# Gate and up by the seven-product block scheme, part sums carried between PSUM banks, the weight blocks' sums on GpSimd

## The chip, the cores and the metric

The kernel runs on the 8 cores of one Trainium2 chip. Each core takes half of one batch row: 2,056 tokens: the two halves overlap by 16, and the second half's first 16 outputs are dropped. There is no traffic between the cores. The metric is the device time in microseconds of the slowest core.

## The reference

One layer: a SwiGLU block, a token-mixing block, a second SwiGLU block, a final norm. Width 1024, hidden width 2816.

```python
def swiglu(h, w_gate, w_up, w_down):
    return (jax.nn.silu(h @ w_gate) * (h @ w_up)) @ w_down

x = x + 0.5 * swiglu(rms_norm(x, norm_ffn1), ffn1_w_gate, ffn1_w_up, ffn1_w_down)
h = rms_norm(x, norm_mix)
v, gate_b, gate_c, u = split(h @ w_in)              # 512 columns each
y_a = gate_b * causal_depthwise_conv(gate_c * v, conv_w)
y_b = grouped(trailing_mean(u) - u, pool_w) * pool_scale
x = x + concat(y_a, y_b) @ w_out
x = x + 0.5 * swiglu(rms_norm(x, norm_ffn2), ffn2_w_gate, ffn2_w_up, ffn2_w_down)
return rms_norm(x, norm_final)
```

## The kernel before

All activations lie transposed: channels on the 128 partitions, tokens along the free dimension. A core's 2,056 tokens are five tiles A to E of 512, 512, 512, 264 and 256 columns, in two groups: (A, B) and (C, D, E). Each group runs through all stages: first gate/up, down, w_in with its mixers, w_out, second gate/up, down. The residual is held in fp32 (`xs`), the normalised input in bf16 (`hb`, eight chunks of 128 channels), the hidden layer in bf16 (`hid`, 22 chunks).

Weights come as slabs through `ring`, six slots of 4,096 bf16 columns. A slab of gate/up holds 256 columns of the hidden layer, for gate and for up, so 11 slabs make a stage. Each load is one DMA issued by GpSimd's queue (line 433) that casts fp32 to bf16; it waits for TensorE's last use of the slot. In before GpSimd does nothing else.

`gu_work` makes, for each 128 columns of the hidden layer and each tile, eight matmuls for gate and eight for up into two banks of the rotation (six banks; two more serve the norm sums). `ffn_evac` then takes them out: ScalarE writes silu of the gate bank to `silu` (line 544), VectorE multiplies it by the up bank into `hid` (line 547). `gateup` has the order of slabs and tiles: the first slabs for one tile after the other (skew), then all tiles slab by slab, so that a tile's norm can end while another tile computes. `down` follows with 22 matmuls for each output chunk; `norm_accum` and `norm_apply` make the next norm's squares, their sum (line 491) and the normalised chunks (line 524) on ScalarE and VectorE.

The order on each engine is settled when the program is built. TensorE, GpSimd and SyncE go in the order in which the code adds their operations (except for a few TensorE operations marked floating); ScalarE and VectorE take, in a planner's estimate of time, whatever is ready first, and equal ones by due time. On the chip each engine runs its list in that order and waits on semaphores; nothing overtakes.

```python
fixed = {e: [op for op in self.all if op.eng == e and not op.floating] for e in ("pe", "pool", "sp")}
```

Of the kernel before, what the change touches and what calls it, by code (L numbers as in the profile page):

```python
# [25 lines left out]
WIDTHS = (512, 512, 512, 264, 256)  # L26
GROUPS = ((0, 1), (2, 3, 4))

XW = (520, 512, 512)
XHOME = ((0, 0), (1, 0), (2, 0), (0, 0), (0, 264))  # L30
XPIECES = (("l", "r"), ("l", "r"), ("a",), ("l",), ("r",))

HPIECES = (("a",), ("l", "r"), ("a",), ("l",), ("r",))
# [3 lines left out]
XBLOCKS = (512, 256, 256, 512, 264, 256)  # L37

NSLOT = 6
# [4 lines left out]
NSILU = 3  # L44
# [26 lines left out]
def _build_wstream(inp):  # L71
# [6 lines left out]
    for k in (1, 2):  # L78
# [3 lines left out]
        for s in range(11):  # L82
            off, n = SLABS[("gu", k, s)]
            blk = np.stack([wg[:, :, 256 * s:256 * (s + 1)], wu[:, :, 256 * s:256 * (s + 1)]], axis=2)
            w[:, off:off + n] = blk.reshape(128, n)
# [213 lines left out]
class TileD:  # L299
    def part(self, name, lo, w, piece):  # L300

        t = TileD(self.i)
        t.name, t.W, t.tok0 = name, w, self.tok0 + lo
        t.col, t.xcol = self.col + lo, self.xcol + lo
        t.xpieces = t.pieces = (piece,)
        t.sq = []
        return t

    def __init__(self, i):
        self.i = i  # L310
        self.name = "ABCDE"[i]
        self.W = WIDTHS[i]
        self.tok0 = sum(WIDTHS[:i])
        self.group = [k for k, g in enumerate(GROUPS) if i in g][0]
        self.col = sum(WIDTHS[j] for j in GROUPS[self.group] if j < i)
        self.xslot, self.xcol = XHOME[i]
        self.xpieces = XPIECES[i]
        self.pieces = HPIECES[i]
        self.is_first = i == 0

def build_program():
# [11 lines left out]
    with ExitStack() as es:  # L333
# [31 lines left out]
        sem = {e: es.enter_context(nc.semaphore(f"sem_{e}")) for e in ("pe", "act", "dve")}  # L365
# [13 lines left out]

        def next_bank():  # L380
            return nxt("bank", NROT)

        def float_bank():
            return NROT + nxt("fbank", 8 - NROT)

        def x_ap(t, c, lo=0, hi=None):
            hi = t.W if hi is None else hi
            return xs[t.xslot][:, c, t.xcol + lo:t.xcol + hi]

        def x_reg(t, c):  # L390
            return [("x", t.xslot, c, p) for p in t.xpieces]
# [4 lines left out]
        def h_reg(t, c):  # L396
            return [("h", c, p) for p in t.pieces]
# [5 lines left out]
        def hid_reg(t, f):  # L403
            return [("hid", f, p) for p in t.pieces]
# [4 lines left out]
        def rstd_reg(t):  # L409
            return [("rstd", p) for p in t.pieces]  # L410
# [4 lines left out]
        def acc_reg(t):  # L415
            return [("acc", p) for p in t.pieces]
# [515 lines left out]
```

How the kernel before makes its waits and increments, by code:

```python
            def run(eng_name, e):  # L850
                for op in S.ops[eng_name]:
                    for dep, cnt in op.waits:
                        if cnt is not None:
                            e.wait_ge(dsem(dep), cnt)
                        else:
                            e.wait_ge(sem[dep.eng], dep.sigidx)
                    ins = op.emit(e)
                    if ins is None:
                        continue
                    if op.dma_key is not None:
                        ins.then_inc(dsem(op.dma_key), 16)
                    elif op.signal:
                        ins.then_inc(sem[op.eng], 1)
```

## Time and profile before

| | |
|---|---|
| median of 3 runs | 1127.31 us (1127.07 to 1133.38) |
| span of the profiled execution (slowest core) | 1125.8 us (cores 1122.7 to 1125.8) |
| TensorE busy | 1102.1 us, 98% |
| VectorE, ScalarE, GpSimd busy | 413.0, 312.4, 51.5 us |
| weight loads (GpSimd's queue) | 81.93 MB written, 42.7% of 16 DMA engines |
| granted TensorE clock | 0.997 to 0.998 on all cores |

The page counts an engine busy while an instruction runs. Matmuls overlap, so a matmul's own duration (379 ns for 512 columns) is longer than the step from one to the next; the step is read from the chain of waits, where runs of equal matmuls stand with their number. An engine that is idle costs something only where TensorE later waits for it.

### The profile page before, as it was taken

The numbers are of one execution on the slowest core, as the hardware profiler recorded it, in microseconds if no ns is written. First come the engines' busy times: TensorE is split into PE (matmuls) and PEld (weight loads), VectorE is DVE, ScalarE is ACT, GpSimd is POOL, SyncE is SP. The second block draws the span as 40 slices with busy tenths as digits, with TensorE's granted clock in tenths as the row PEclk, the third lists the DMA queues.
The fourth block names the chain that finished last, engine by engine and source line by source line (L and its number), as shares of the span: only waits on it lengthen the run. The fifth ranks groups of instructions, "written<-read, shape, count | busy, mean of one in ns | idle before, by whom it ended". The sixth has DMA issues, their size and how long they took to land.

```text
span 1125.8 us, 17450 instructions; the slowest of 8 cores (1122.7 to 1125.8 us)
## 1 busy us (share of the span) xinstructions
PE 1102.1 (98%) x6368; PEld 621.5 (55%) x6368; DVE 413.0 (37%) x808; ACT 312.4 (28%) x645; POOL 51.5 (5%) x101
## 2 busy tenths in 40 slices
PE   5999999999999999999999999999999999999997
PEld 2644444444444444444446766576576576666656
DVE  3411211248774112232445222223877722222225
ACT  4411111124533114111225212112455421112123
POOL 1100000000000000000000000000000000000000
PEclk9999999999999999999999999999999999999999
DMA  9984221742762645226492862225709617322124
GB/s 184 172 156 82 52 52 27 117 77 46 115 110 38 112 77 134 55 40 112 75 208 108 128 111 53 52 33 86 122 1 145 119 31 121 64 52 53 27 52 152
DMA packets 25060, 99.95 MB, mean 89 GB/s; under 512 B 2832, under 2 KB 9104, under 8 KB 18832
## 3 DMA queue, kind: packets, MB, share of 16 engines
q0 software_dynamic: 13968, 81.93, 42.7%
q1 hardware_dynamic: 10320, 16.36, 4.5%
q8 instruction: 53, 0.87, 0.3%
q10 hardware_dynamic: 688, 0.54, 0.1%
q14 instruction: 31, 0.25, 0.1%
HBM read 172.32 MB, written 8.42 MB: 161 GB/s over the span
## 4 chain that ended last, share of the span: by engine, by line
PE 96%; DMA 2%; DVE 1%; ACT 1%; issue 0%; SPq 0%; DVEq 0%; ACTq 0%; POOLq 0%
PE ps L452 88%; PE ps L460 8%; DMA xs<-xT 1%; DMA ring<-wst 1%; DVE hb L524 0%; PE ps L500 0%; DVE xs L518 0%; DVE xs L736 0%; ACT silu L544 0%; ACT rstd L507 0%; ACT rstd L510 0%; ACT sq L474 0%; SPq L769 0%; DVE hid L547 0%; DVEq L849 0%
## 5 line engine op out<-in xcount | busy, mean ns | idle before, releaser
L452 PE MATMUL ps<-hb,ring 128*128 128x512 bf16 (+2 forms) x3800 | 659.6, 335 | 0.0
L452 PEld LDWEIGHTS ps<-hb,ring 128*128 128x128 bf16 x3800 | 371.8, 98 | 281.5
L452 PE MATMUL ps<-hid,ring 128*128 128x512 bf16 (+2 forms) x1864 | 337.8, 343 | 1.4 <-DVE xs L736 1.4
L547 DVE TENSOR_TENSOR hid<-silu,ps 128x512 bf16<-128x512 f32 (+2 forms) x224 | 128.1, 575 | 415.1 <-PE ps L452 383.5
L452 PEld LDWEIGHTS ps<-hid,ring 128*128 128x128 bf16 x1864 | 182.3, 98 | 154.4 <-issue 1.7
L544 ACT ACTIVATE silu<-ps 128x512 f32<-128x512 f32 (+2 forms) x224 | 113.0, 507 | 432.8 <-PE ps L452 396.5
L474 ACT ACTIVATE sq<-xs 128x512 bf16<-128x512 f32 (+2 forms) x151 | 77.1, 527 | 279.8 <-DVE xs L604 236.9
L604 DVE SCALAR_TENSOR_TENSOR xs<-ps,xs 128x512 f32<-128x512 f32 (+2 forms) x80 | 46.9, 586 | 164.1 <-PE ps L452 160.5
L433 POOL DMA_DIRECT2D ring<-wst x96 | 50.8, 533 | 1022.5 <-PE ps L452 814.3
L524 DVE SCALAR_TENSOR_TENSOR hb<-xs,gains_sb,rstd 128x512 bf16<-128x512 f32 (+2 forms) x128 | 69.4, 614 | 29.4 <-ACT rstd L510 29.4
L460 PE MATMUL ps<-hb,ring 128*128 128x512 bf16 (+2 forms) x424 | 74.7, 327 | 2.7 <-DMA ring<-wst 2.0
L460 PEld LDWEIGHTS ps<-hb,ring 128*128 128x128 bf16 x424 | 40.1, 97 | 34.6 <-issue 7.3
L491 DVE TENSOR_TENSOR acc<-acc,sq 128x512 bf16<-128x512 bf16 (+2 forms) x94 | 33.9, 361 | 34.4 <-ACT sq L474 32.8
L676 DVE SCALAR_TENSOR_TENSOR t1b<-zext,convw_sb,t1b 128x512 f32<-128x512 f32 (+2 forms) x40 | 25.7, 642 | 11.1 <-ACT t1b L672 10.5
L460 PE MATMUL ps<-hid,ring 128*128 128x264 bf16 (+2 forms) x216 | 27.7, 286 | 0.0
L736 DVE TENSOR_TENSOR xs<-ps,xs 128x512 f32<-128x512 f32 (+2 forms) x40 | 22.9, 582 | 8.0 <-PE ps L452 7.5
L460 PEld LDWEIGHTS ps<-hid,ring 128*128 128x128 bf16 x216 | 21.1, 98 | 5.7
L524 DVE SCALAR_TENSOR_TENSOR xs<-xs,gains_sb,rstd 128x512 f32<-128x512 f32 (+1 forms) x32 | 20.5, 680 | 7.1 <-ACT rstd L510 7.1
L636 DVE TENSOR_TENSOR lvl<-lvl 128x512 f32<-128x512 f32 (+9 forms) x30 | 17.6, 586 | 0.9
L788 PE MATMUL ps<-sq,ones_sb 128*128 128x512 bf16 (+1 forms) x16 | 6.3, 439 | 10.6 <-ACT sq L786 10.6
L544 ACT ACT_TABLE_LOAD x10 | 12.8, 1283 | 8.6 <-PE ps L460 8.1
L507 ACT ACTIVATE rstd<-ps,eps_sb 128x512 f32<-128x512 f32 (+2 forms) x21 | 12.3, 588 | 10.0 <-PE ps L500 6.4
(45 smaller groups left out, 197.0 us busy)
## 6 DMA issues: line engine op xcount, KB each, us to landing
ring<-wst POOLq DMA_DIRECT2D x48, 1024.0 KB, 13.1
ring<-wst POOLq DMA_DIRECT2D x32, 704.0 KB, 6.4
ring<-wst POOLq DMA_DIRECT2D x8, 768.0 KB, 10.2
outT<-xs SPq DMA_DIRECT2D x12, 512.0 KB, 7.7
xs<-xT SPq DMA_DIRECT2D x8, 512.0 KB, 9.6
xs<-xT SPq DMA_DIRECT2D x12, 256.0 KB, 6.1
ring<-wst POOLq DMA_DIRECT2D x8, 256.0 KB, 11.3
xs<-xT SPq DMA_DIRECT2D x4, 264.0 KB, 4.6
```

Source lines behind the costliest of these rows:

```text
L433: lambda e, slot=slot, lo=q * step, hi=(q + 1) * step, off=off: e.dma_start(out=ring[:, slot, lo:hi], in_=wst[:, off + lo:off + hi]),
L452: ins = pe.matmul(banks[bank][:, 0:W], lhsT=l, rhs=r, start=(i == 0), stop=(i == n - 1))
L460: S.add("pe", lambda pe, l=l, r=r, bank=bank, W=W, start=start, stop=stop: pe.matmul(banks[bank][:, 0:W], lhsT=l, rhs=r, start=start, stop ...
L474: S.add("act", lambda e, i=i, t=t, c=c: e.activation(out=sq[:, i, 0:t.W], in_=x_ap(t, c), func=AF.Square), reads=x_reg(t, c), writes=[("sq ...
L491: S.add("dve", lambda e, a=a, b=b, o=o: e.tensor_tensor(out=o, in0=a, in1=b, op=ALU.add), reads=rd, writes=wr, name="sqadd", cost=160.0 + ...
L524: S.add("dve", lambda e, t=t, c=c, gi=gi, o=o: e.scalar_tensor_tensor(out=o, in0=x_ap(t, c), scalar=gains[:, gi, c:c + 1], in1=rstd_ap(t), ...
L544: S.add("act", lambda e, si=si, bg=bg, W=W: e.activation(out=silu[:, si, 0:W], in_=banks[bg][:, 0:W], func=AF.Silu), reads=[("ps", bg)], w ...
L547: S.add("dve", lambda e, si=si, bu=bu, W=W, t=t, f=f: e.tensor_tensor(out=hid_ap(t, f), in0=silu[:, si, 0:W], in1=banks[bu][:, 0:W], op=AL ...
L604: S.add("dve", lambda e, t=t, d=d, bank=bank, W=W: e.scalar_tensor_tensor(out=x_ap(t, d), in0=banks[bank][:, 0:W], scalar=0.5, in1=x_ap(t, d),
L636: S.add("dve", lambda e, prev_ap=prev_ap, li=li, lo=lo, sh=sh, W=W: e.tensor_tensor(out=lvl[:, li, lo:HALO + W], in0=prev_ap(lo, HALO + W) ...
L676: S.add("dve", lambda e, zb=zb, tb=tb, j=j, k=k, W=W: e.scalar_tensor_tensor(out=t1b[:, tb, 0:W], in0=zext[:, zb, HALO - 2 + k:HALO - 2 + ...
L736: S.add("dve", lambda e, t=t, o=o, bank=bank, W=W: e.tensor_tensor(out=x_ap(t, o), in0=banks[bank][:, 0:W], in1=x_ap(t, o), op=ALU.add), r ...
```

## The change

Gate and up of two tiles of equal width are seen as a product of two blocks by two. Rows: the left and the right tile (l, r). Inner dimension: chunks 0 to 3 and 4 to 7 of the normalised input (k = 0, 1). Columns: gate and up. So a11, a12 are the left tile's two halves of chunks, a21, a22 the right one's; b11, b21 the gate weights for the two halves, b12, b22 those of up. Seven block products of four matmuls each take the place of eight (Winograd's form), for every *item*: 128 hidden columns of one pair of tiles.

* **Pairs and widths.** The first group stays A, B at 512. The second has C and D of 516, each halved into 258: pair PC is the two halves of C, PD those of D. The second group's other stages run their tiles as two parts of 258.
* **Sums of the input**, five for a pair and stage (`Pair.sums`, VectorE, line 741): three new blocks in `hs`, two in place in `hb`.
* **Sums of the weights**, four for a slab (`wsums`, GpSimd, line 762), over 1,024 bf16 columns each: t1, t2, t3 into a region of `mix` (three buffers), t4 in place in the slab. The first three are a chain and wait for one another by a semaphore. There are 40 slabs so treated; the first two of each stage of the first group stay as before (`direct`).
* **Part sums between banks.** TensorE accumulates onto what is in a bank. ScalarE copies a bank to another bank (line 820) or to `e4`; VectorE adds `e4` and a bank into another bank (line 839) or into `c22` in SBUF (line 850). Up of the right tile then comes from `c22`, so its product with silu (line 676) reads SBUF twice; the left one's reads a bank.
* **Order.** The seven products of an item don't stand together: they are interleaved with those of the items before and after it (table OFFS, in products).
* **Room.** The ring has four slots (six before); the mixers' buffers are laid into one region, `mix`, that is shared with the weights' sums and with an early copy of D's input.
* The slab's layout puts the four weight blocks behind one another (four quarters).

The core of the diff:

```diff
-NSLOT = 6
+NSLOT = 4
+NT = 3
+WSUM_ENG = "pool"
+BANK_A = (0, 1)
+BANK_E = (2, 3)
+BANK_BC = (4, 5, 6)
...
+            def sums(self, late=0.0):
...
+                sub("s4", x(2), xr(2), q(1, 0), qr(1, 0), q(0, 0), qr(0, 0))
+                sub("s1", x(0), xr(0), q(1, 1), qr(1, 1), q(0, 0), qr(0, 0))
+                sub("s2", x(1), xr(1), q(0, 1), qr(0, 1), q(0, 0), qr(0, 0))
+                sub("s5", q(1, 0), qr(1, 0), q(1, 0), qr(1, 0), q(1, 1), qr(1, 1))
+                sub("s3", q(0, 1), qr(0, 1), q(0, 1), qr(0, 1), q(1, 1), qr(1, 1))
...
+        def wsums(k, s):
...
+                S.add(WSUM_ENG, lambda e: e.tensor_tensor(out=o, in0=x, in1=y, op=alu), reads=xreg + yreg, writes=oreg,
+                      name="wsum", cost=ns_wsum(1024), late=1500.0)
...
+            op(*t[0], *q[0], *q[2], ALU.add)
+            op(*t[1], *t[0], *q[1], ALU.subtract)
+            op(*t[2], *q[3], *t[1], ALU.subtract)
+            op(*q[0], *q[0], *q[1], ALU.subtract)
+            return {"t1": t[0], "t2": t[1], "t3": t[2], "t4": q[0], "b12": q[1], "b21": q[2], "b22": q[3]}
+
+        OFFS = (("p4", -1), ("p1", 0), ("p2", 4), ("p7", 5), ("p3", 8), ("p5", 9), ("p6", 17))
...
+                A, E = BANK_A[n % 2], BANK_E[n % 2]
+                if p == "p1":
+                    st["b"] = BANK_BC[nxt("bc", 3)]
+                    B = st["b"]
+                    go(A, "t1", "a11", True)
+                    seeded(B)
+                    copy(banks[B][:, 0:W], banks[A][:, 0:W], ("ps", B), A)
+                elif p == "p4":
+                    go(E, "b12", "s4", True)
...
+                    copy(e4[:, i, 0:W], banks[E][:, 0:W], ("e4", i), E)
+                elif p == "p2":
+                    go(A, "t2", "s1", False)
+                    S.add("dve", lambda e, i=st["e4"], A=A, E=E, W=W: e.tensor_tensor(out=banks[E][:, 0:W], in0=e4[:, i, 0:W],
+                                                                     in1=banks[A][:, 0:W], op=ALU.add),
...
+                elif p == "p7":
+                    go(st["b"], "b21", "s2", False)
+                    st["sl"] = do_silu(pr.l, st["b"])
+                elif p == "p3":
+                    go(A, "t3", "a22", False)
...
+                    S.add("dve", lambda e, i=st["e4"], A=A, W=W: e.tensor_tensor(out=c22[:, i, 0:W], in0=e4[:, i, 0:W],
+                                                                               in1=banks[A][:, 0:W], op=ALU.add),
...
+                    copy(banks[C][:, 0:W], banks[A][:, 0:W], ("ps", C), A, [("psx", A)])
+                elif p == "p5":
+                    go(E, "t4", "s5", False)
+                    do_hmul(pr.r, f, do_silu(pr.r, E), c22[:, st["e4"], 0:W], ("c22", st["e4"]))
+                else:
+                    go(st["c"], "b22", "s3", False)
+                    do_hmul(pr.l, f, st["sl"], banks[st["c"]][:, 0:W], ("ps", st["c"]))
...
+        def second(skew):
+            out = [(s, fi, p) for p in (PC, PD) for s in range(skew) for fi in range(2)]
+            return out + [(s, fi, p) for s in range(skew, 11) for p in (PC, PD) for fi in range(2)]
```

Three places in the order. First, GpSimd where the second group's first gate/up begins. The rows ahead in both programs are the loads of the down stage's slabs (2,816 columns). Before, in the list of GpSimd:

```order
L433 DMA ring<-wst 128x2816 [waits sem_pe,dma_ring_2_0]
L433 DMA ring<-wst 128x4096 [waits sem_pe,dma_ring_3_0]
L433 DMA ring<-wst 128x4096 [waits sem_pe,dma_ring_4_0]
L433 DMA ring<-wst 128x4096 [waits sem_pe,dma_ring_5_0]
L433 DMA ring<-wst 128x4096 [waits sem_pe,dma_ring_0_0]
```

And of the change (line 529 is the load, line 762 a weight sum):

```order
L529 DMA ring<-wst 128x2816 [waits sem_pe,dma_ring_1_0]
L529 DMA ring<-wst 128x4096 [waits sem_pe,dma_ring_2_0]
L529 DMA ring<-wst 128x4096 [waits sem_pe,dma_ring_0_0]
L529 DMA ring<-wst 128x4096 [waits sem_pe,dma_ring_3_0]
L529 DMA ring<-wst 128x4096 [waits sem_pe,dma_ring_1_0]
L762 TENSOR_TENSOR mix<-ring 128x1024 [waits sem_dve,sem_act,dma_ring_2_0,dma_xe_0]
L762 TENSOR_TENSOR mix<-mix,ring 128x1024 [waits sem_dve,sem_act,sem_pool]
L762 TENSOR_TENSOR mix<-ring,mix 128x1024 [waits sem_dve,sem_act,sem_pool,dma_xe_1]
L762 TENSOR_TENSOR ring<-ring 128x1024
```

The first weight sum now stands behind four loads, and each of the four waits for TensorE to leave a slot of the down stage in front.

Second, VectorE in the middle of the second group's last gate/up. Before, one row for every evacuated block (two of each tile's width in turn):

```order
L547 TENSOR_TENSOR hid<-silu,ps 128x512 [waits sem_pe,sem_act] x2
L547 TENSOR_TENSOR hid<-silu,ps 128x264 [waits sem_pe,sem_act] x2
L547 TENSOR_TENSOR hid<-silu,ps 128x256 [waits sem_pe,sem_act] x2
```

Of the change, one item and the start of the next:

```order
L839 TENSOR_TENSOR ps<-e,ps 128x258 [waits sem_pe]
L850 TENSOR_TENSOR c<-e,ps 128x258 [waits sem_pe]
L676 TENSOR_TENSOR hid<-silu,ps 128x258 [waits sem_pe]
L676 TENSOR_TENSOR hid<-silu,c 128x258 [waits sem_dve,sem_act]
L839 TENSOR_TENSOR ps<-e,ps 128x258 [waits sem_pe]
```

Each item has four operations where two stood; the product of silu and c stands directly ahead of the sum into the next item's bank (line 839).

Third, TensorE in the same stretch, a period of seven products (p2, p7, the next item's p4 and p1, then p3, p5 and an older item's p6). Before, blocks of eight matmuls followed one another (`L452 MATMUL ps<-hb,ring`). Of the change:

```order
L575 MATMUL ps<-hs,mix 128x258 [waits sem_act]
L575 MATMUL ps<-hs,mix 128x258 x3
L575 MATMUL ps<-hs,ring 128x258 x4
L575 MATMUL ps<-hs,ring 128x258 [waits sem_act]
L575 MATMUL ps<-hs,ring 128x258 x3
L575 MATMUL ps<-hb,mix 128x258 [waits sem_dve,sem_act]
L575 MATMUL ps<-hb,mix 128x258 x3
L575 MATMUL ps<-hb,mix 128x258 [waits sem_dve]
L575 MATMUL ps<-hb,mix 128x258 x3
L575 MATMUL ps<-hb,ring 128x258 x8
```

p2 waits for ScalarE's copy of p1, p4 for the right tile's silu, p1 for the bank that the item before last used, and p3 for VectorE's sum of line 839.

## Rows read from the trace of the kernel before

**Rows 1.** The page's first part: busy us, share of the span, instructions by engine.

```profile
span 1125.8 us, 17450 instructions; the slowest of 8 cores (1122.7 to 1125.8 us)
PE 1102.1 (98%) x6368; PEld 621.5 (55%) x6368; DVE 413.0 (37%) x808; ACT 312.4 (28%) x645; POOL 51.5 (5%) x101
```

**Rows 2.** What TensorE waited for: us in total, times, longest us.

```profile
PE ps L788 <- ACT sq L786: 10.6, 5, 8.1
PE ps L460 <- DMA ring<-wst: 2.0, 1, 2.0
PE ps L452 <- DVE xs L736: 1.4, 1, 1.4
```

**Rows 3.** Chain of waits, pieces in steady stretches: start us, us, matmuls.

```profile
38.28 3.49 PE ps L452 x32
...
363.53 74.25 PE ps L452 x344
...
825.54 0.90 PE ps L460 x8
```

**Rows 4.** Groups by shape, TensorE: count, busy us, mean ns; idle before.

```profile
L452 PE MATMUL ps<-hb,ring 128*128 128x256 bf16 x824 | 93.6, 273 | 0.0
L452 PE MATMUL ps<-hb,ring 128*128 128x264 bf16 x760 | 88.9, 276 | 0.0
...
L452 PEld LDWEIGHTS ps<-hb,ring 128*128 128x128 bf16 x3800 | 371.8, 98 | 281.5
```

**Rows 5.** Windows over the four gate/up stages, busy us by engine, clock, DMA.

```profile
core 0: us, PE busy (x) PEld busy (x) DVE busy (x) ACT busy (x) POOL busy (x), PEclk, DMA share, GB/s
...
885.00:1039.00 154.00, 153.51 (x1052) 102.75 (x1051) 41.74 (x89) 35.70 (x74) 5.80 (x11) 1.00 0.40 71
sum 615.00, PE 613.77 PEld 348.75 DVE 176.39 ACT 156.27 POOL 25.34; mean PE 153.44 PEld 87.19 DVE 44.10 ACT 39.07 POOL 6.33
```

**Rows 6.** GpSimd: line 433 by source, and the page's DMA issues (us to landing).

```profile
L433 POOL DMA_DIRECT2D ring<-wst x96: 527/527/662, 12.0 to 1074.0; - x96
...
ring<-wst POOLq DMA_DIRECT2D x48, 1024.0 KB, 13.1
```

**Rows 7.** Groups by shape, VectorE.

```profile
L547 DVE TENSOR_TENSOR hid<-silu,ps 128x512 bf16<-128x512 f32 x128 | 87.6, 687 | 301.1 <-PE ps L452 282.7 <-ACT silu L544 17.6 <-PE ps L500 0.4
...
L491 DVE TENSOR_TENSOR acc<-acc,sq 128x512 bf16<-128x512 bf16 x50 | 21.1, 423 | 25.2 <-ACT sq L474 24.5 <-DVE acc L491 0.7
...
L524 DVE SCALAR_TENSOR_TENSOR hb<-xs,gains_sb,rstd 128x512 bf16<-128x512 f32 x64 | 43.2, 745 | 20.5 <-ACT rstd L510 20.5
...
L547 DVE TENSOR_TENSOR hid<-silu,ps 128x264 bf16<-128x264 f32 x44 | 18.7, 429 | 49.8 <-PE ps L452 46.1 <-ACT silu L544 3.7
...
L491 DVE TENSOR_TENSOR acc<-acc,sq 128x256 bf16<-128x256 bf16 x24 | 6.9, 288 | 4.2 <-ACT sq L474 3.7 <-DVE acc L491 0.2
...
L680 DVE TENSOR_TENSOR hid<-t1b,silu 128x264 bf16<-128x264 f32 x4 | 1.7, 425 | 0.0
```

**Rows 8.** Groups by shape, ScalarE.

```profile
L544 ACT ACTIVATE silu<-ps 128x264 f32<-128x264 f32 x44 | 17.1, 391 | 66.7 <-PE ps L452 57.4 <-PE ps L460 6.6 <-DVE hid L547 2.1
...
L672 ACT ACTIVATE t1b<-zext,convw_sb 128x264 f32<-128x264 f32 x4 | 2.1, 516 | 0.0
...
L669 ACT COPY silu<-ps 128x264 f32<-128x264 f32 x4 | 1.5, 379 | 3.4 <-PE ps L452 3.4
```

**Rows 9.** Timeline at 920 us: start us, us, engine, operation [idle before].

```profile
920.58 3.66 PE L452 MATMUL ps<-hb,ring 128*128 128x256 bf16 x32
920.84 0.39 ACT L544 ACTIVATE silu<-ps 128x256 f32<-128x256 f32 x1 [1.36 <-PE ps L460]
921.33 0.42 DVE L547 TENSOR_TENSOR hid<-silu,ps 128x256 bf16<-128x256 f32 x1 [1.33 <-ACT silu L544]
```

**Rows 10.** Timeline at 879 us, where TensorE waited for VectorE.

```profile
878.87 0.42 DVE L736 TENSOR_TENSOR xs<-ps,xs 128x264 f32<-128x264 f32 x1
...
879.45 3.65 PE L452 MATMUL ps<-hid,ring 128*128 128x256 bf16 x32 [1.45 <-DVE xs L736]
```

More of the change, by code:

```diff
@@ L462, in mm_one, with product, emit @@
                 reads=reads, writes=[("ps", bank)], name=name + "1", cost=ns_pe(W))
+        def product(bank, W, pairs, reads, fresh, name):
+            n = len(pairs)
+            if fresh:
+                bank_w[bank] = W
+            assert bank_w[bank] >= W
+            def emit(pe, bank=bank, W=W, pairs=pairs):
+                ins = None
+                for i, (l, r) in enumerate(pairs):
+                    ins = pe.matmul(banks[bank][:, 0:W], lhsT=l, rhs=r, start=(fresh and i == 0), stop=(i == n - 1),
+                                    skip_group_check=True)
+                return ins
+            S.add("pe", emit, reads=reads, writes=[("ps", bank)], name=name, cost=n * ns_pe(W))
         def norm_accum(t, c, short=False):
@@ L494, in norm_finish @@
         def norm_finish(t, gi, final=False, late=0.0, step=0.0, paired=False):
-            W = t.W
-            bank = float_bank()
-            n = len(t.parts)
-            for k, (r, reg) in enumerate(t.parts):
-                S.add("pe", lambda pe, bank=bank, r=r, k=k, n=n, W=W: pe.matmul(banks[bank][:, 0:W], lhsT=ones[:, :],
-                                                                              rhs=r, start=(k == 0), stop=(k == n - 1)),
-                      reads=[reg, ("ones",)], writes=[("ps", bank)], name="ss", cost=ns_pe(W), floating=True)
@@ L503, in norm_finish @@
-            norm_apply(t, bank, gi, final, late, step, paired)
-        def norm_apply(t, bank, gi, final, late, step, paired=False):
-            W = t.W
-            S.add("act", lambda e, t=t, bank=bank, W=W: e.activation(out=rstd_ap(t), in_=banks[bank][:, 0:W], func=AF.Ln,
-                                                                     bias=epsb[:, 0:1], scale=1.0),
-                  reads=[("ps", bank), ("eps",)], writes=rstd_reg(t), name="ln", cost=ns_act(W), table="ln")
+            for u in t.parts:
+                W = u.W
+                bank = float_bank()
+                bank_w[bank] = W
+                n = len(t.sums)
+                lo = u.lo if u is not t else 0
+                for k, (r, reg) in enumerate(t.sums):
+                    S.add("pe", lambda pe, bank=bank, r=r, k=k, n=n, W=W, lo=lo: pe.matmul(
+                        banks[bank][:, 0:W], lhsT=ones[:, :], rhs=r(lo, lo + W), start=(k == 0), stop=(k == n - 1)),
+                        reads=[reg, ("ones",)], writes=[("ps", bank)], name="ss", cost=ns_pe(W), floating=True)
+                norm_ln(t, u, bank)
@@ new lines, in norm_finish, with norm_ln @@
+            norm_apply(t, gi, final, late, step, paired)
+        def norm_ln(t, u, bank):
+            last = u is t.parts[-1]
+            before = [] if u is t.parts[0] else rstd_reg(t.parts[0])
+            S.add("act", lambda e, u=u, bank=bank: e.activation(out=rstd_ap(u), in_=banks[bank][:, 0:u.W], func=AF.Ln,
+                                                                bias=epsb[:, 0:1], scale=1.0),
+                  reads=[("ps", bank), ("eps",)] + before, writes=rstd_reg(u), name="ln" if last else "lnp",
+                  cost=ns_act(u.W), table="ln")
@@ L807, in build_program @@
         for k in range(NWARM):
[L808 removed]
+            S.add("pe", lambda pe: pe.matmul(banks[NROT - 1][:, :], lhsT=ones[:, :], rhs=sq[:, last, 0:WMAX], start=True, stop=True),
                   reads=[("sq", last), ("ones",)], writes=[("ps", NROT - 1)], name="warm", cost=430.0)
```

569 lines of the change are left out of this document (379 added, 190 removed).

## Prediction

> **What bounds the kernel now.** I read the page's first part, then the waits, then the groups by shape, then the chain of waits. TensorE is busy 98% of a span of 1125.8 us; VectorE 37%, ScalarE 28%, GpSimd 5% [rows 1]. The waits leave TensorE only 16 us of named idling, most of it at the start [rows 2]. So time here is columns streamed. Every step inside a steady run costs the same: 344 matmuls of 512 columns take 74.25 us (215.8 ns), 8 of 264 take 0.90 us (112.5 ns), 32 of 256 take 3.49 us (109.1 ns) [rows 3]; the means by shape (276 and 273 ns at 264 and 256) hold overlap and are not steps [rows 4]. Counting before by the order of the program: 3,718 of 512 columns, 1,256 of 264 and 1,394 of 256 give 802.3 + 141.3 + 152.1 = 1095.7 us; the other 30.1 us of the span are the start, the end and small waits. In the four gate/up stages (615 us) TensorE is busy 613.8 us at a granted clock of 1.00, VectorE 176 us, and GpSimd's 25 us are nothing but the issue of weight loads [rows 5, 6]. A gate/up stage is thus worth what TensorE's columns and any new wait make of it.
>
> **Removed.** A product of two blocks by two takes seven block products for eight. By the order of the changed program TensorE has 2,321 matmuls of 512 columns, 4,673 of 258 and 137 of 256. A 258-column step lies between the measured 256 and 264: 110.0 ns. Sum 500.9 + 514.0 + 14.9 = 1029.8 us, so **-65.9 us**. Weight loading stays hidden: it is 98 ns [rows 4] under 110.
>
> **Added, in the steady part.** For one item (one 128-wide block of the hidden layer for a pair of halves) ScalarE has five operations instead of two activations, VectorE four instead of two products. At 258 columns an item is 28 matmuls, 3.08 us; VectorE's four are near 0.43 us each, 1.7 us [rows 7], ScalarE's five near 0.38, 1.9 us [rows 8]. Both fit by share. A copy from bank to bank and an add written to a bank have no row; I take them at the rows of the same width with one end in SBUF, and nothing and the 0.52 us of ScalarE's slowest operation at 264 columns bound them [rows 8].
>
> What matters is the loop through the banks. Latencies: TensorE leaves a 256-column group at 920.58, ScalarE starts on it at 920.84 (0.26 us) and ends at 921.23, VectorE starts at 921.33 (0.10) [rows 9]; VectorE ends at 879.29, TensorE resumes at 879.45 (0.16) [rows 10]. Let t be 0 at product p1 of an item, one product 0.44 us. Product p6 of an older item ends at 1.76, so VectorE's left product runs 2.02 to 2.45; next in its order stands the right product (both inputs in SBUF), 2.45 to 2.88; then the sum into bank E, whose TensorE input ended at 2.20 and could have started at 2.46: 2.88 to 3.31, plus 0.14 to 0.16 back to TensorE, 3.45 to 3.47. Product p3 stands at 3.52. **Slack: about 0.05 us**; at 512 columns the same sum gives 1.1 us (steps 0.87, operations 0.69). Queued behind that sum are p3, p5 and every later product. I take 2 us for jitter (0 to 9: 0.1 us on 88 items).
>
> **Added on GpSimd.** 40 slabs by four sums of 1,024 bf16 columns, 160 instructions. No row of before shows GpSimd computing. From below, VectorE's same operation: 423 ns at 512, 288 at 256 [rows 7], so 0.69 us at 1,024. From above, a whole slab streams through the DMA engines in 13.1 us [rows 6], a quarter in 3.3 us. I take the middle, 2.0 us; neither end is nearer. The Trainium skill ("GPSIMD Engine Reference", 3.1) has a two-input add of 2,048 fp32 at 4,497 ns on GpSimd against 2,293 on VectorE; halved that is an estimate of 2.25 us, and the sum would be some 20 us higher, through the starts and the wait below.
>
> A slab's four sums are 8.0 us plus a load's issue of 0.53 [rows 6], against 12.1 us of TensorE per slab in the first group (14 products of 0.87) and 12.3 in the second: hidden in the steady part, up to 2.9 us a sum.
>
> Not hidden at a stage's start. GpSimd runs in program order, and the changed order puts four loads ahead of the first sums, the last waiting for TensorE's last use of its slot, which is the end of the work in front. So p1 can't start until 2.0 us after that, p2 4.0, p3 6.0, p5 8.0, and the second slab's are 10 to 16. In the second group (products of 0.44 us, two items a slab, then slab two) TensorE idles 1.6 + 1.6 + 0.2 + 1.6 on the first slab and about 2.2 on the next: 7.2 us. In the first group its products are twice as long and it idles 2.2. Two stages each: **+18.8 us** (1 at 0.69 us a sum, 48 at 3.3).
>
> **Smaller.** Each stage starts with p2 behind one copy: 0.6 to 0.9 us, four times, **+3**. Where w_out of the second group meets its last gate/up, VectorE's order has, between the first part of the last tile's residual adds and its first bank sum, eight normalising operations (0.75 us), five block sums (about 0.70 by the bf16 slope), 14 residual adds and seven sums of squares (0.43 each), 18.5 us, against 14 us of w_out and 1.8 of the first four products; before, one wait of 1.4 us stood there [rows 2, 7]: **+3**. The first matmul needs two quarters of its slab, not one, and an issue is 0.53 us [rows 6]: **+0.5**. The loads in total are the same.
>
> **The unknown wait.** In before no VectorE operation ran beside a GpSimd one that reads SBUF: the issues keep 527 ns from minimum to median [rows 6], which says something of issues only. The right product and GpSimd's sum both read streams from SBUF. Lower bound of what they cost one another: nothing. Upper: the product waits until GpSimd's operation is over. With 0.05 us of slack any part of that is paid by TensorE in the second group. I take the upper end for products that come while a sum runs, since a stretched operation costs as surely as a held one. GpSimd sums for 8.0 of 12.3 us: 2.6 of 4 right products meet one, half of 2.0 us left, less slack 0.95: 2.5 us a slab, 22 slabs, **54 us**. In the first group 1.3 a slab meet one, and only the part over 1.1 us counts, on average 0.2: 18 slabs, **5**. At the start of the second group's last gate/up, VectorE's normalising and block sums meet sums too: **5**.
>
> Sum: 1125.8 - 65.9 + 18.8 + 3 + 3 + 2 + 0.5 + 64 = 1151.2. The profiled execution lies 1.5 us under the median, so **1152.7, say 1152 us**.
>
> **Rivals.**
> *VectorE and GpSimd don't disturb one another.* Then the 64 us fall away: 1152 - 64 = **1088 us**, 1070 at 0.69 us a sum and 1105 at 2.8. For it: the constant issues. It ends on the other side; it decides from about 1.6 us of wait a slab in the second group (36 us over 22 slabs): below that the change gains over 1%. The place is line 676's product with c. The Trainium skill ("SBUF — State Buffer", Who interferes with whom) speaks against this rival: a VectorE instruction with two SBUF inputs and a GpSimd instruction that reads SBUF exclude one another for the whole instruction. No run here shows it yet; by that rule it is 1152, without it 1088.
> *GpSimd becomes the bound.* Over 2.9 us a sum TensorE waits for weights at every slab. At 3.3: 13.2 + 0.5 a slab, 1.5 us too long, 40 slabs, 60 us, and 48 for the starts, without any hold: 1125.8 - 65.9 + 48 + 8.5 + 60 + 1.5 = **1178 us**; with the hold it passes 1200.
> *The loop doesn't fit by itself.* If bank-to-bank operations are 0.2 us longer than I took, 88 items pay 0.15 to 0.35 us, 13 to 30 us on the undisturbed case: **1101 to 1118 us**.
>
> **How the numbers follow.** Held products 0.52 (its own range 1120 to 1190), undisturbed 0.35, GpSimd bound 0.08, loop too long 0.05. A measurement of this kernel tells about 1% from no change, 11 us. Faster than 1116: 0.35, half of the loop's case, and a sliver of held products with cheap sums: 0.38. Slower than 1139: most of held and GpSimd's: 0.54. Within: 0.08. The range must reach into both sides: 1082 leaves out the cheapest undisturbed cases, 1195 most of GpSimd's bound.
>
> **What would show it.** Right: TensorE's matmul steps unchanged at 110 and 216 ns; the group of line 575 with idle time in front put down to VectorE (bank sum, line 839) in the second group and little in the first; the product with c much longer on average, or late, against the product with ps beside it; 7 us of idling at the start of each second-group stage put down to GpSimd. Wrong: products with c at 0.43 us with none of them late (then 1088); GpSimd sums spaced by more than 2.9 us with TensorE waiting for line 762 in every slab (then 1178); or a granted clock below 1.00 in those stages, which nothing here prices.

## The result, and the profile after

| | before | changed |
|---|---|---|
| median | 1127.46 us | 1219.37 us |
| executions compared | 1127.3 us | 1205.6 to 1210.1 us (middle 1207.2) |
| ratio, 95% interval | | 1.070 (1.067 to 1.074) |

The change makes the kernel 7% slower; 1152 us was predicted, range 1082 to 1195. In some executions the cores of one die show a lower granted clock and the time is longer: such a one was profiled, so the rows of the changed kernel below are those of core 5, on the other die (span 1197.5 us).

The page's first part for that core (busy time, share of the span, instructions; before: [rows 1]):

```profile
PE 1066.3 (89%) x7131; PEld 697.1 (58%) x7131; DVE 673.9 (56%) x1087; ACT 456.9 (38%) x1030; POOL 404.7 (34%) x261
```

TensorE has shed work, 1102 to 1066 us, and idles 131 us where it idled 24. GpSimd, whose 25 us in the four gate/up stages were load issues [rows 5], is busy 405 us in all, 354 of them with sums.

TensorE's waits on that core (what it waited for, total us, times, longest; before: [rows 2]):

```profile
PE ps L575 <- DVE ps L839: 71.3, 56, 7.2
PE ps L575 <- ACT ps L820: 12.3, 7, 6.1
PE ps L1084 <- ACT sq L1082: 10.1, 5, 6.0
PE ps L575 <- POOL mix L762: 8.6, 4, 3.3
```

The start (line 1084) is as before. The new entry is the bank sum of line 839, 71.3 us in 56 waits; weight sums that aren't ready (line 762) account for 8.6 us only.

VectorE's and GpSimd's groups by shape (busy us, mean ns of one, idle before; before: [rows 7]):

```profile
L676 DVE TENSOR_TENSOR hid<-silu,c 128x258 bf16<-128x258 f32 x88 | 90.2, 1025 | 0.7 <-ACT silu L669 0.3
L676 DVE TENSOR_TENSOR hid<-silu,c 128x512 bf16<-128x512 f32 x36 | 64.4, 1788 | 2.6 <-ACT silu L669 2.6
L676 DVE TENSOR_TENSOR hid<-silu,ps 128x258 bf16<-128x258 f32 x88 | 37.3, 424 | 38.7 <-PE ps L575 38.6
L839 DVE TENSOR_TENSOR ps<-e,ps 128x258 f32<-128x258 f32 x88 | 37.1, 422 | 0.4 <-PE ps L575 0.4
L649 DVE SCALAR_TENSOR_TENSOR xs<-xs,gains_sb,rstd 128x512 f32<-128x512 f32 x16 | 25.2, 1630 | 3.3 <-ACT rstd L635 3.3
L762 POOL TENSOR_TENSOR mix<-ring 128x1024 bf16<-128x1024 bf16 x40 | 89.2, 2229 | 0.6
```

The same product costs 424 ns with one input from PSUM and 1025 ns with both in SBUF. The bank sum, which waits behind it, isn't longer itself. A GpSimd sum takes 2.2 us (2.0 was taken). The final norm of the first group (line 649), two SBUF inputs too, takes 1630 ns on average, against 745 at that width in [rows 7]: the eight operations of its second tile take some 2.5 us each, the eight of its first tile their own time.

One product that isn't held, then one that is, in the order of time (start, duration, engine, what; rows of other operations left out):

```profile
670.82 0.42 DVE L676 TENSOR_TENSOR hid<-silu,c 128x258 bf16<-128x258 f32 x1
671.15 0.42 DVE L839 TENSOR_TENSOR ps<-e,ps 128x258 f32<-128x258 f32 x1
676.87 2.12 POOL L762 TENSOR_TENSOR mix<-mix,ring 128x1024 bf16<-128x1024 bf16 x1
676.98 2.29 DVE L676 TENSOR_TENSOR hid<-silu,c 128x258 bf16<-128x258 f32 x1
679.20 0.42 DVE L839 TENSOR_TENSOR ps<-e,ps 128x258 f32<-128x258 f32 x1
679.76 0.60 PE L575 MATMUL ps<-hb,mix 128*128 128x258 bf16 x4 [1.47 <-DVE ps L839]
```

The held product starts 0.11 us into a sum and ends 0.28 us after the sum's end; the bank sum starts as it ends, and TensorE has idled 1.47 us. The item two before, with GpSimd idle, has its product in 0.42 us and no wait. VectorE's operations overlap as TensorE's do: the bank sum at 671.15 starts 0.33 us after the product, which lasts 0.42.

Gate/up stretches (us, busy of TensorE, its weight loads, VectorE, ScalarE, GpSimd, granted clock, DMA; before: [rows 5]):

```profile
577.00:602.00 25.00, 9.49 (x45) 5.93 (x46) 22.68 (x13) 5.48 (x12) 24.02 (x11) 0.65 0.99 222
602.00:757.00 155.00, 135.19 (x1190) 114.93 (x1191) 92.53 (x173) 75.25 (x214) 77.39 (x44) 0.99 0.38 76
926.00:952.00 26.00, 13.54 (x70) 8.64 (x70) 22.11 (x15) 9.88 (x19) 24.45 (x11) 0.63 0.15 31
```

The steady stretch loses 20 of 155 us. The two starts are worse: TensorE works 9.5 us of 25, VectorE is busy with 13 operations that would take some 8 us by themselves, and the granted clock is 0.65 and 0.63, so that part of what TensorE does there it does at 1.2 GHz, the lower of its two levels (1.2 and 2.4 GHz), after it had idled.

### The profile page after: what moved, and what is told of

It reads as the page before. It is cut to its first block, busy times and chain, and to the rows that moved or that the text cites. A ratio compares the mean times of both kernels' runs of the same rounds, so it can differ in the third digit from the quotient of the medians.

```text
span 1226.6 us, 20752 instructions; the slowest of 8 cores (1197.5 to 1226.6 us)
## 1 busy us (share of the span) xinstructions
PE 1089.8 (89%) x7084; PEld 703.5 (57%) x7131; DVE 674.1 (55%) x1087; ACT 456.8 (37%) x1030; POOL 404.1 (33%) x261
## 4 chain that ended last, share of the span: by engine, by line
PE 69%; issue 13%; DVE 8%; DMA 5%; ACT 2%; POOL 1%; DVEq 0%; SPq 0%; ACTq 0%; POOLq 0%
PE ps L552 32%; PE ps L575 29%; PE ps L561 7%; DMA ring<-wst 4%; DVE ps L839 2%; DVE hb L649 1%; DMA xs<-xT 1%; POOL mix L762 1%; DVE xs L649 1%; DVE hid L676 1%; ACT silu L669 1%; DVE c L850 1%; DVE acc L607 1%; ACT L628 0%; PE ps L619 0%
## 5 line engine op out<-in xcount | busy, mean ns | idle before, releaser
L552 PE MATMUL ps<-hid,ring 128*128 128x258 bf16 (+1 forms) x1993 | 315.7, 321 | 3.1 <-DMA ring<-wst 2.0
L575 PE MATMUL ps<-hb,mix 128*128 128x258 bf16 (+1 forms) x987 | 175.4, 312 | 83.8 <-DVE ps L839 68.8
L669 ACT ACTIVATE silu<-ps 128x258 f32<-128x258 f32 (+2 forms) x268 | 120.8, 453 | 241.3 <-PE ps L575 208.9
L575 PE MATMUL ps<-hs,ring 128*128 128x258 bf16 (+1 forms) x985 | 171.0, 317 | 6.0 <-ACT silu L669 2.8
L575 PE MATMUL ps<-hb,ring 128*128 128x258 bf16 (+1 forms) x986 | 164.0, 309 | 1.3 <-ACT ps L820 0.9
L676 DVE TENSOR_TENSOR hid<-silu,c 128x258 bf16<-128x258 f32 (+1 forms) x124 | 153.3, 1237 | 3.2 <-ACT silu L669 2.9
L820 ACT COPY ps<-ps 128x258 f32<-128x258 f32 (+1 forms) x248 | 106.1, 428 | 105.7 <-PE ps L575 67.4
L575 PEld LDWEIGHTS ps<-hs,ring 128*128 128x128 bf16 x992 | 99.6, 101 | 56.3 <-issue 16.7
L552 PE MATMUL ps<-hb,ring 128*128 128x258 bf16 (+2 forms) x844 | 129.1, 311 | 1.5 <-DMA ring<-wst 1.2
L575 PEld LDWEIGHTS ps<-hb,ring 128*128 128x128 bf16 x992 | 98.4, 99 | 46.9 <-issue 7.3
L552 PEld LDWEIGHTS ps<-hb,ring 128*128 128x128 bf16 x848 | 82.7, 98 | 44.5 <-issue 1.9
```

The lines of the kernel that those rows point to most:

```text
L552: ins = pe.matmul(banks[bank][:, 0:W], lhsT=l, rhs=r, start=(i == 0), stop=(i == n - 1))
L575: ins = pe.matmul(banks[bank][:, 0:W], lhsT=l, rhs=r, start=(fresh and i == 0), stop=(i == n - 1), skip_group_check=True)
L669: S.add("act", lambda e, si=si, bg=bg, W=W: e.activation(out=silu[:, si, 0:W], in_=banks[bg][:, 0:W], func=AF.Silu), reads=[("ps", bg)], w ...
L676: S.add("dve", lambda e, si=si, W=W, t=t, f=f: e.tensor_tensor(out=hid_ap(t, f), in0=silu[:, si, 0:W], in1=up, op=ALU.mult), reads=[("silu ...
L820: S.add("act", lambda e: e.copy(out=to, in_=of), reads=[("ps", bank)] + behind, writes=[reg], name="pcopy", cost=ns_act(W))
```

## The experiments

The theory: a GpSimd sum and a VectorE operation with two SBUF inputs exclude one another; TensorE pays through the bank sum behind the product, and at the stage starts through the normalising. Times are set beside 1127.3 us before and 1207.2 us changed.

**Sums left out, or only the writes kept.** The first kernel makes no sums, the second puts two fills with a constant in each one's place. The code in this section is shortened.

```
-            op(*t[0], *q[0], *q[2], ALU.add)          (and three more)
-            return {"t1": t[0], "t2": t[1], "t3": t[2], "t4": q[0], ...
+            return {"t1": q[0], "t2": q[1], "t3": q[3], "t4": q[2], ...
```

> The changed kernel with GpSimd's 160 sums left out: the products take the weight blocks as loaded, so the output is not the reference's, while every load, matmul, copy and bank sum stays. GpSimd only issues loads. Theory (a GpSimd sum holds VectorE's operations with two SBUF inputs, TensorE pays through the bank sum of line 839, and the clock falls where TensorE idles): the loop itself fits, products with c at 0.43 and 0.69 us, granted clock 1.00 again, 1065 to 1095 us. Rival A (the loop through the banks doesn't fit by itself): TensorE still waits some 70 us for line 839 and the time stays over 1130. Rival B (the clock is what costs, and falls by itself in this order of work): clock under 0.98 and over 1110.

```
-                S.add(WSUM_ENG, lambda e: e.tensor_tensor(out=o, in0=x, in1=y, op=alu), ...
+                for _ in range(2):
+                    S.add(WSUM_ENG, lambda e: e.memset(o, 0.02), ...
```

> Each GpSimd sum is replaced by two fills of its output with a constant, behind the same loads and ahead of the same products, so GpSimd stays busy at the same places but reads nothing; the output is not the reference's. Theory (what holds VectorE is that both read SBUF at once): products with c at 0.43 and 0.69 us although GpSimd is busy, TensorE's waits for line 839 under 15 us, 1070 to 1110 us, more by some us where the two fills last longer than a sum. Rival C (a sum costs by being late or by occupying GpSimd, whatever it reads): if two fills last about as long as a sum, 2.2 us, the time stays over 1180. Rival D (any GpSimd access to SBUF holds VectorE): products with c stay near 1.0 and 1.8 us.

Measured: 1095.8 us without sums (0.972, 0.971 to 0.973), 1109.2 us with fills (0.985, 0.982 to 0.988). The first lies 0.8 us above what the theory gave, and the granted clock, 0.989 to 0.994 by core, didn't come back to 1.00 quite. The second kernel's groups by shape, and then its wait for the bank sum (line numbers one or two higher):

```profile
L764 POOL MEMSET mix<- 128x1024 bf16 x240 | 228.7, 953 | 24.3 <-POOL mix L764 0.6 <-DVE xs L650 0.5
L677 DVE TENSOR_TENSOR hid<-silu,c 128x258 bf16<-128x258 f32 x88 | 37.0, 421 | 0.1
L677 DVE TENSOR_TENSOR hid<-silu,c 128x512 bf16<-128x512 f32 x36 | 24.7, 686 | 3.6 <-ACT silu L670 3.6
```

```profile
PE ps L576 <- DVE ps L841: 2.4, 5, 0.7
```

Two fills last 1.9 us, near a sum's 2.2, at the same places; products with c keep 421 and 686 ns, and the bank sum is waited for 2.4 us, not 71.3. So neither lateness nor a busy GpSimd costs 100 us, and the loop through the banks fits by itself. What a sum does and a fill doesn't is to read and to add; that it is the reading that holds VectorE is the likeliest cause, though no run has GpSimd read without adding. The Trainium skill ("SBUF — State Buffer", Who interferes with whom) says just this: a VectorE instruction with two SBUF inputs contends with a GpSimd one that reads SBUF, not with one that only writes. The rows agree on both halves, 1025 ns and 421.

**c kept in its bank.** The right product reads c from PSUM, and ScalarE's copy goes ahead of the add (the first two lines are put in words, the others are code):

```
-   dve: c22[:, i, 0:W] = e4[:, i, 0:W] + banks[A]        act: banks[C] <- banks[A], behind it
+   act: banks[C] <- banks[A]        dve: banks[A] = e4[:, i, 0:W] + banks[A], behind it
-   do_hmul(pr.r, f, do_silu(pr.r, E), c22[:, st["e4"], 0:W], ("c22", st["e4"]))
+   do_hmul(pr.r, f, do_silu(pr.r, E), banks[A][:, 0:W], ("ps", A))
```

> The changed kernel with one operand moved: c is left in its PSUM bank (the add of line 834 writes bank A, behind the copy to bank C) and the right product of line 676 reads it there, so that no operation of the steady loop has two SBUF inputs. Everything is computed. GpSimd's sums stay as they are. Theory: products with c at 0.43 and 0.69 us, the waits for line 839 fall from 71 us to some 20 us, what is left being the final norm and the normalising operations at the stage starts, 1110 to 1150 us. Rival C (the sums cost by being late): within 1% of the changed kernel, 1195 to 1219 us. Rival A (the loop doesn't fit): over 1170 us, with the product with c short.

Measured: 1140.1 us (1.012, 1.010 to 1.014). The product's group, and then one start in the order of time:

```profile
L676 DVE TENSOR_TENSOR hid<-silu,ps 128x258 bf16<-128x258 f32 x176 | 66.7, 420 | 1.4 <-PE ps L575 1.1 <-DVE hid L676 0.2
```

```profile
561.48 10.16 DVE L649 SCALAR_TENSOR_TENSOR xs<-xs,gains_sb,rstd 128x512 f32<-128x512 f32 x4 [2.25 <-ACT rstd L635]
571.57 0.42 DVE L839 TENSOR_TENSOR ps<-e,ps 128x258 f32<-128x258 f32 x1
571.90 9.84 DVE L649 SCALAR_TENSOR_TENSOR xs<-xs,gains_sb,rstd 128x512 f32<-128x512 f32 x4
```

All 176 products take 420 ns while GpSimd makes the same sums, and 67 us come back: that is what the products with c cost. TensorE waits 8.3 us for the bank sum and 16.4 us, in five waits, for a product whose bank it needs. The kernel lies 31 us over the one with fills. By difference these go to the other operations with two SBUF inputs (and to the sums' 0.3 us over two fills): here eight operations of a final norm take 20.0 us, one to a sum, instead of 6. The normalising operations of the second group, with fills and here, show the same:

```profile
L650 DVE SCALAR_TENSOR_TENSOR hb<-xs,gains_sb,rstd 128x516 bf16<-128x516 f32 x40 | 27.7, 749 | 4.5 <-ACT rstd L636 4.5
L649 DVE SCALAR_TENSOR_TENSOR hb<-xs,gains_sb,rstd 128x516 bf16<-128x516 f32 x40 | 38.1, 1010 | 7.4 <-ACT rstd L635 7.4
```

With the square sums VectorE's groups outside the products grow by some 35 us in all; the run below tests one of them.

**The order, and the size of a sum.** In the first kernel the product with c goes behind the next item's bank sum; in the second each sum is cut in two.

```
-   do_hmul(pr.r, f, do_silu(pr.r, E), c22[...], ...)               at p5
+   behind[n + 1] = (pr.r, f, do_silu(pr.r, E), c22[...], ...)      at p5
+   if n in behind: do_hmul(*behind.pop(n), after=[("dsum",)])      at p2, after the bank sum
```

> The changed kernel with VectorE's order changed in one place: the right product with c stands behind the next item's bank sum (line 839 before), no longer ahead of it. Everything is computed, GpSimd's sums stay. Theory (the hold is paid because the bank sum, with 0.05 us of slack, is queued behind the held product): products with c stay as long as they are, 1.0 and 1.8 us on average, but TensorE's waits for the bank sum fall from 71 to under 25 us, and the time to 1140 to 1175 us; the stage starts, where other operations are held, stay. Rival E (held products cost wherever they stand, since VectorE has no time to spare): 1190 us or more, the waits only pass to another line.

```
+                for c in (0, 512):
-                    out=o, in0=x, in1=y
+                    out=o[:, c:c + 512], in0=x[:, c:c + 512], in1=y[:, c:c + 512]
```

> The changed kernel with each GpSimd sum cut into two of 512 columns, so 320 instructions for 160; everything is computed. Half a sum should take 1.1 to 1.3 us (a fixed part comes twice). Theory (a product with c that meets a sum waits for the end of that one instruction, not of the slab's four): what it can be held falls by half, the mean of the product with c from 1.03 to 0.7 to 0.8 us at 258 columns, the waits for line 839 from 71 to 25 to 45 us, 1150 to 1185 us. Rival C (a sum costs by being late or by occupying GpSimd): GpSimd is busy longer, so the time stays at 1200 us or rises.

Measured: 1152.7 us for the order (1.021, 1.019 to 1.024), 1158.9 us for the halves (1.027, 1.025 to 1.030). The product's group and the wait for the bank sum in the order's kernel, then the same with a half sum in the halves':

```profile
L676 DVE TENSOR_TENSOR hid<-silu,c 128x258 bf16<-128x258 f32 x88 | 90.5, 1028 | 15.1 <-DVE ps L840 10.9 <-ACT silu L669 3.5 <-ACT e L821 0.5
```

```profile
PE ps L575 <- DVE ps L840: 13.9, 8, 7.0
```

```profile
L763 POOL TENSOR_TENSOR mix<-ring 128x512 bf16<-128x512 bf16 x80 | 97.7, 1221 | 7.0 <-DMA ring<-wst 0.7
L676 DVE TENSOR_TENSOR hid<-silu,c 128x258 bf16<-128x258 f32 x88 | 70.0, 796 | 0.5 <-ACT silu L669 0.5
```

```profile
PE ps L575 <- DVE ps L840: 26.0, 44, 5.1
```

With the order changed the products are as long as ever at 258 columns (1028 ns; at 512 columns they fell from 1788 to 1262, which wasn't expected), and the wait goes from 71.3 to 13.9 us: the price lay in what was queued behind. With halves GpSimd works longer (2.4 us a whole sum) and the kernel is 48 us faster, since a product waits for one instruction's end. Rivals C and E fall.

**The starts.** The final norm of the second tile goes behind the second group's first gate/up, where GpSimd makes no sums, in the kernel with c in its bank and in one with the sums on VectorE (below).

```
-            norm_finish(t, G_FINAL, final=True, step=800.0)       for both tiles
+            norm_finish(t, G_FINAL, apply=False)                  for B
+        end1_late(B)                                              behind strassen(1, second(2))
```

> The kernel with c in its bank, and the final norm of the first group's second tile (8 operations of line 649 with two SBUF inputs) moved from the start of the second group's first gate/up to behind it, where GpSimd makes no sums. Everything is computed. Theory: at that start these eight take 20.0 us with c in its bank, one per sum of 2.5 us, TensorE loses some 18 us over 550 to 600 us, and the granted clock falls to 0.72 and 0.74; moved, most of it comes back, 1138 to 1120 to 1130 us, with the clock of that start above 0.9. Rival F (the start waits for the weight sums themselves, not for VectorE): 1133 us or more, with line 762 named in TensorE's waits there.

Measured: ratio 0.998 (0.994 to 1.001), about 1125 us (executions from 1120.8 to 1132.4). The start before this move and with it (columns as above):

```profile
550.00:575.00 25.00, 13.28 (x66) 7.42 (x64) 17.61 (x12) 6.26 (x13) 18.55 (x10) 0.72 1.01 174
575.00:600.00 25.00, 18.71 (x140) 15.00 (x139) 14.29 (x24) 9.13 (x25) 10.50 (x5) 0.74 0.61 217
```

```profile
550.00:575.00 25.00, 21.55 (x100) 10.03 (x101) 12.22 (x18) 4.96 (x9) 5.57 (x6) 0.98 0.71 125
575.00:600.00 25.00, 21.74 (x175) 17.38 (x174) 8.49 (x23) 13.43 (x34) 21.79 (x11) 0.89 0.77 213
```

TensorE gains 11.3 us in these 50, and the granted clock is back from 0.72 and 0.74 to 0.98 and 0.89. One tile's norm at one start was worth some 15 us; TensorE's idling there and the lower clock went together.

**GpSimd's work alone, in the kernel before.**

```
+            for x, y in ((0, 2), (0, 1), (3, 1), (2, 1)):
+                S.add("pool", lambda e, x=x, y=y: e.tensor_tensor(out=scrap[:, :], in0=part(x), in1=part(y), op=ALU.add), ...
```

> The kernel before the change with GpSimd's work alone added: 152 sums of 1,024 columns over the loaded gate/up slabs, written to a buffer that nothing reads, four behind each weight load; nothing else changes and everything is computed. There every product of VectorE's gate/up loop reads one input from PSUM, and no bank sum stands behind an operation with two SBUF inputs. Theory (only operations with two SBUF inputs are held): products of line 547 stay at 429 and 687 ns while GpSimd is busy, a few normalising operations of line 491 get longer, TensorE's busy share stays 97 to 98%, 1127 to 1139 us. Rival G (GpSimd's reading costs by itself, in loads issued late or in TensorE's and VectorE's access to SBUF): over 1150 us, with line 547 longer or TensorE waiting for weight loads.

Measured: 1207.2 us (1.069, 1.065 to 1.073), so both expectations were wrong: the theory's in the time, rival G's in the reason. A stretch of the steady loop and three elsewhere, then the loop's product, then two of the waits:

```profile
75.00:100.00 25.00, 24.90 (x116) 11.29 (x117) 4.82 (x7) 4.18 (x7) 23.79 (x15) 1.00 0.55 101
350.00:375.00 25.00, 15.78 (x65) 6.58 (x66) 21.96 (x19) 7.97 (x11) 18.60 (x10) 0.88 0.44 84
600.00:625.00 25.00, 10.77 (x42) 4.47 (x42) 21.42 (x14) 7.49 (x13) 23.01 (x12) 0.73 0.96 203
950.00:975.00 25.00, 12.43 (x56) 5.91 (x55) 19.34 (x19) 5.93 (x12) 15.92 (x9) 0.73 0.40 79
```

```profile
L549 DVE TENSOR_TENSOR hid<-silu,ps 128x512 bf16<-128x512 f32 x128 | 87.7, 687 | 301.7 <-PE ps L454 274.4 <-ACT silu L546 18.0 <-ACT sq L476 4.0
```

```profile
PE ps L502 <- DVE sqf L493: 33.9, 5, 14.0
PE ps L462 <- DVE xs L751: 15.1, 2, 12.5
```

In the steady loop, with GpSimd busy 23.8 of 25 us, TensorE works 24.9 of 25 and the product keeps its 687 ns: there the sums cost nothing, as the theory says. On the core shown all of the 80 us lie where VectorE normalises and adds squares. That they meet sums there I had overlooked: with six slots the loads, and the sums behind them, run ahead of TensorE, into the end of the stage in front. In these runs GpSimd's reading costs only where VectorE has two SBUF inputs, and the kernel before had such places too.

**The sums on VectorE.**

```
-WSUM_ENG = "pool"
+WSUM_ENG = "dve"
```

> The weight blocks' sums made on VectorE instead of GpSimd, nothing else; everything is computed. VectorE gets 160 operations of about 0.69 us (estimate by the bf16 slope of rows 7), 110 us more, and GpSimd only issues loads. Theory: products with c at 0.43 and 0.69 us, no long one; what is lost is that a sum of 0.69 us stands ahead of a bank sum: with no slack at 258 columns at most 88 of them cost 0.3 to 0.7 us each, 26 to 60 us on the undisturbed 1070: 1095 to 1140 us. Rival A (the loop doesn't fit): over 1170 us.

> The same move of that final norm in the kernel with the sums on VectorE. Everything is computed. Theory: with no GpSimd sum these eight operations take 0.75 us each, 6 us of VectorE ahead of bank sums at a start where TensorE idles 5.8 us of 25: 1101 to 1094 to 1099 us. Rival F (the start's idling comes from the copies and weight sums): no change, 1099 to 1103 us.

> The kernel with the sums on VectorE and the second tile's final norm moved, and one load changed: the third gate/up slab of the start is issued behind the last piece of the second tile's x, not behind the second slab. Everything is computed. In the run without this the slowest core waits 10.1 us for a square sum whose x came late behind that slab, and spans differ by core from 1084.6 to 1095.3 us. Theory: the slowest core comes to where the fast ones were, 1085 to 1090 us. Rival (x is late for another reason, or the slab is then late): 1092 us or more.

Measured: 0.978 (0.976 to 0.980) of before, 1102.8 us; with the final norm moved 0.969 (0.967 to 0.971), 1093.3 us; with the x load moved ahead of a weight load as well 0.970 (0.967 to 0.974). The sum on VectorE and the product beside it, then the wait for the bank sum, in the first of the three:

```profile
L762 DVE TENSOR_TENSOR ring<-ring 128x1024 bf16<-128x1024 bf16 x40 | 27.4, 684 | 0.0
L676 DVE TENSOR_TENSOR hid<-silu,c 128x258 bf16<-128x258 f32 x88 | 37.1, 421 | 0.2
```

```profile
PE ps L575 <- DVE ps L839: 4.0, 7, 1.5
```

VectorE makes a sum in 0.68 us, with every product at 421 ns: 110 us more work for VectorE and 104 us less for the kernel. I had feared 26 to 60 us of bank sums behind weight sums; TensorE waits 4.0 us. This version beats the kernel before by 2.2%, and by 3.1% with the norm moved. For the x load the theory was wrong and the rival's time came true (1094.6 us): the wait of 10.1 us was gone on the core that had it, but that core stayed the slowest (1092.8 us, others down to 1085.8), slow elsewhere.

## Why the prediction was wrong

The direction was right and more likely than not, the mechanism was the right one, and its place too: line 676's product with c, paid through line 839. The size was a third: 25 us were forecast and 80 measured. By differences between the kernels above, of which the starts' (two fills for a sum) and the last are estimates:

| term | predicted | measured | from |
|---|---|---|---|
| loop without sums | -57.4 (-65.9 + 8.5) | -31.5 | 1095.8 - 1127.3 |
| sums at the stage starts | +18.8 | +13.4 | 1109.2 - 1095.8, fills |
| products with c held | +59 (54 + 5) | +67 | 1207.2 - 1140.1 |
| other operations held | +5 | +31 | 1140.1 - 1109.2 |
| sum | +25.4 | +79.9 | |

- **Columns.** The step of 258 columns is right: in the kernel without sums 25 us of the steady second group hold 228 weight loads, 109.6 ns each (first fence; its waits in the second).

```profile
600.00:625.00 25.00, 25.00 (x230) 22.05 (x228) 12.21 (x32) 14.51 (x42) 1.05 (x2) 1.00 0.48 90
```

```profile
PE ps L575 <- ACT ps L814: 8.6, 9, 2.3
PE ps L575 <- DVE ps L833: 2.1, 5, 0.5
```

- **The smaller terms**, 8.5 us, failed as a sum. Jitter in the bank loop was 2.1 us for 2; the w_out to gate/up passage 4.4 us, 3 more than the 1.4 of before, as forecast; p2 behind copies was 8.6 for 3, since TensorE waits in nine places and not four. The rest of the missing 26 us (57.4 less 31.5) lies in the four gate/up stages too. On core 7 of the kernel without sums they last 26 us longer than their matmul steps, where before it was 5; on core 4, the slowest, 9 us more. The same stretch on core 4 and on core 7:

```profile
425.00:450.00 25.00, 18.72 (x66) 7.11 (x64) 9.65 (x19) 15.95 (x29) 0.53 (x1) 0.80 0.71 172
425.00:450.00 25.00, 23.11 (x108) 10.30 (x107) 13.76 (x25) 20.97 (x35) 1.06 (x2) 1.00 0.66 138
```

  It holds 66 matmuls for 108, 9 us of the 10.7 between these cores: on core 4 ScalarE's square sums wait for x to land, TensorE idles 2.3 and 3.3 us behind them, and the granted clock falls to 0.80. So cores differ, 1083.8 to 1094.5 us without sums, where before they lay within 3 us (1122.7 to 1125.8), and the slowest counts. With the sums on VectorE, what makes a core slow stays open; moving one load didn't change it.
- **The unknown wait, second group** (54 us). The upper end was right to take, and that the term came near is in part luck. "2.6 of 4 right products meet one, half of 2.0 us left" is 57 products held for 1.0 us; on core 5, 33 of the 88 are held, for 1.6 us on average, most of a sum. Why they start so early in a sum isn't shown. The slack is about 0.25 us, not 0.05: the prediction put VectorE's operations 0.43 us apart, and they start 0.33 apart. 33 times 1.6 less 0.25 is 45 us, an estimate; the two steady stretches on core 5 lose 20 and 21 us, where the kernel with c in its bank loses about 1.
- **The unknown wait, first group** (5 us). The step that failed: "only the part over 1.1 us counts, on average 0.2" took a product of 0.69 us whose extra wait is at most what is left of one sum. The mean product took 1788 ns, 1.1 us over its own time: 20 of 36 are held, near the 23 forecast, but for 2.0 us on average and not 1.0. What goes past 1.1 us adds up to 18 us, and by as much the group's two stages are longer than in the kernel with c in its bank.
- **"VectorE's normalising and block sums meet sums too: 5"** is the step that failed most: 31 us. It counted one start. The final norm of the first group's second tile, the normalising operations of the second group and the square sums meet sums as well, an operation among sums waits out one, and a queue of them stands around the first bank sums, so slack doesn't hide it. Moving that final norm gave 15 us back; the rest is by difference, and some of it is the clock.
- **The clock.** "A granted clock below 1.00 in those stages, which nothing here prices" came true, mostly at the starts, after TensorE had idled, and it is within the terms above. Two rows of the second group's first start on core 5:

```profile
592.02 1.02 PE L575 MATMUL ps<-hb,mix 128*128 128x258 bf16 x4 [7.16 <-DVE ps L839]
592.84 1.06 PE L575 MATMUL ps<-hb,ring 128*128 128x258 bf16 x4
```

  Four matmuls take 0.82 us from one row to the next, 0.21 us a step for 0.11. In the stretches at the lower level TensorE is busy 39 us in the changed kernel, 45 with c in its bank, 23 with fills, 16 without sums (core 4) and 0 before. Half of that, an estimate, is the most that the lower level can have cost: 19, 22, 12 and 8 us. The prediction has no term for it.
- **Rivals.** The bound of 1.6 us a slab was wrong: 1088 and 36 are 1124 us, and a gain of over 1% (1116) needs less than some 1.3 us. Undisturbed (1088 us) is excluded as it stood, though without a reading GpSimd the kernel comes to 1109. GpSimd as the bound is excluded: line 762 is waited for 8.6 us in all. The loop too long is excluded: 2.4 us with fills. The price of a sum was 2.2 us for the 2.0 taken; the Trainium skill's figure ("GPSIMD Engine Reference", 3.1), which is for fp32, gave an estimate of 2.25, and the rows of these bf16 sums agree with it.

## What to carry to other kernels

Before work goes to GpSimd, list VectorE's operations with two SBUF inputs anywhere in its time range, in the stages on either side too, and count each that meets a reading GpSimd instruction as waiting that instruction out, with all that is queued behind. Then choose among four remedies that cut the cost here: one input in PSUM, an order that puts the urgent operation first, shorter GpSimd instructions, or the work on VectorE itself, where it took 0.68 us instead of 2.2. Only the last made this kernel faster than the one before. An engine's low share of busy time says nothing of whether a neighbour can use its time for free.

## What the hardware showed that I had not expected

Where VectorE has a row of operations with two SBUF inputs beside a row of sums, the two take turns one for one: eight operations of 0.75 us took 20.0 us, 2.5 us each. GpSimd pays little for it; sums in that stretch:

```profile
566.02 2.56 POOL L762 TENSOR_TENSOR mix<-ring 128x1024 bf16<-128x1024 bf16 x1
568.78 2.32 POOL L762 TENSOR_TENSOR mix<-mix,ring 128x1024 bf16<-128x1024 bf16 x1 [0.20 <-POOL mix L762]
```

They take 2.3 to 2.6 us, where one alone takes 2.12. Cutting a sum in two costs little: 1.22 us for 512 columns, 2.2 for 1,024, so about 0.2 us are fixed, an estimate. And fills, which only write, don't hold VectorE: beside fills of 1,024 columns, 0.95 us each, the product with c kept 421 ns.
